# Differential attention with one key tile against three query tiles, two 64-row score matmuls in two banks, and an Exp up to 768 wide

### What is the reference?

```python
SEQ, PAST_LEN, N_HEADS, HEAD_DIM, V_DIM = 2048, 4096, 4, 64, 128   # CHUNK = 64

def alibi_slopes():
    return 2.0 ** (-8.0 * jnp.arange(1, N_HEADS + 1, dtype=F32) / N_HEADS)

def diff_attend(q, k, v, qpos, kpos, lam, mask):
    """q (B,Q,H,2,E), k (B,K,H,2E), v (B,K,H,V) -> (B,Q,H,V) = (softmax1 - lam*softmax2) v."""
    kk = k.reshape(k.shape[:3] + (2, HEAD_DIM))
    s = jnp.einsum('bqhme,bkhme->bhmqk', q.astype(F32), kk.astype(F32)) * (HEAD_DIM ** -0.5)
    dist = jnp.abs(qpos[:, None] - kpos[None, :]).astype(F32)
    s = s - alibi_slopes()[None, :, None, None, None] * dist
    if mask is not None:   # prompt: (kpos // CHUNK) <= (qpos // CHUNK); running streams: none
        s = jnp.where(mask, s, -jnp.inf)
    p = jax.nn.softmax(s, axis=-1)
    w = p[:, :, 0] - lam * p[:, :, 1]
    return jnp.einsum('bhqk,bkhv->bqhv', w, v.astype(F32))

def subln(o, g_subln, lam_init):
    return rmsnorm(o, g_subln) * (1.0 - lam_init)
```

### Which lines change?

- A prompt slot now holds one key tile against up to three query tiles (a first group of one tile, then five groups of three): 204 prompt slots. The two maps are two matmuls of 64 rows, one on partitions 0 to 63 and one on 64 to 127, up to 384 columns each, into two banks. Both read `qT` and `kT` where they are.
- The distance bias is a bias per key in the Exp, which is up to 2 x 384 columns wide. The part of the bias that depends on the query alone cancels in the softmax; for head 0, with the steepest slope, it is added by two more matmuls. Tiles on the diagonal get the correction by two matmuls.
- The padded copies (`vb`, six DMAs a head and the zero rows) are gone.
- Value matmuls are as before in number and size, and run two slots behind; six accumulators lie in two banks, and the first values of a group are held back by two slots behind the last of the group before.
- A slot of the running streams holds twice as much (36 slots), with 64-column matmuls of 64 rows per key tile and map, in place of 128-column ones against a zero-padded query.
- The end of a group on VectorE works on three accumulators at a time; there are 24 groups, each with its own norm rate on ScalarE.
- Buffers move: the attention's output goes over `qT`, `w_out` partly over `kT`, and the weights of the stages behind change places.

New lines of the core (the old functions are printed above; LAG is the distance in slots from Exp to values):

```diff
+    GROUPS = [(0, 1), (1, 3), (4, 3), (7, 3), (10, 3), (13, 3)]
     def slots(self):
...
         sample = []
         for s in range(2):
             for hp in range(2):
+                sample += [("s", s, hp, c, hh) for c in range(4) for hh in range(2)]
+                sample.append(("n", s, hp))
         order = []
+        prompt = [("p", h, g, kt) for h in range(4) for g, (a, m) in enumerate(self.GROUPS) for kt in range(a + m)]
+        for k, it in enumerate(prompt):
             order.append(it)
+            if k % 5 == 4 and k >= 9 and sample:
                 order.append(sample.pop(0))
         return order
-    LAG = 3
+    LAG = 2
+    RING = 6
+    def p_width(self, it):
+        h, g, kt = it[1:]
+        a, m = self.GROUPS[g]
+        off = max(0, kt - a)
+        return off, 128 * (m - off)
...
+    def value_steps(self):
+        order = self.slots()
+        at, plan, queue, last = {}, {}, [], None
+        n = 0
+        while len(at) < len(order):
+            if n - self.LAG >= 0 and n - self.LAG < len(order):
+                queue.append(n - self.LAG)
+            done = 0
+            while queue and done < 2:
+                it = order[queue[0]]
+                if it[0] == "p" and it[3] == 0 and last is not None and n < last + 2:
+                    break
+                k = queue.pop(0)
+                at[k] = n
+                plan.setdefault(n, []).append(k)
+                done += 1
+                if it[0] == "p" and it[3] == sum(self.GROUPS[it[2]]) - 1:
+                    last = n
+            n += 1
+        return order, at, plan
...
+    def pool_attn_bias(self, e):
+        G = self.G
+        e.iota(self.kbi[:, :], pattern=[[128, 16]], base=-13 * 128, channel_multiplier=1, allow_small_or_imprecise_dtypes=True
+               ).then_inc(G["a_stg"].sem, G["a_stg"].up("bias"))
+        G["a_stg"].wait_ge(e, "bias")
+        for h in range(4):
+            x = e.tensor_scalar(out=self.kb[:, 16 * h:16 * h + 16], in0=self.kbi[:, :], scalar1=-192.0 if h else 0.0, scalar2=SLOPES[h],
+                                op0=ALU.add, op1=ALU.mult)
+        x.then_inc(G["a_kb"].sem, G["a_kb"].up(0))
...
     def pe_scores(self, e, n, it):
+        G = self.G
+        pair = self.ps[2 * (n % 2)], self.ps[2 * (n % 2) + 1]
+        if n >= 2:
+            G["a_ex"].wait_ge(e, n - 2)
         if it[0] == "p":
+            h, g, kt = it[1:]
+            a, m_ = self.GROUPS[g]
+            off, w = self.p_width(it)
+            diag = kt >= a
+            q0 = h * T + (a + off) * 128
+            if diag:
                 for m in range(2):
+                    e.matmul(pair[m][:, 0:128], lhsT=self.idb[:, :], rhs=self.corr[:, h * 128:(h + 1) * 128], start=True, stop=False)
+            for c0, c1 in ((0, 128), (128, w)) if diag and w > 128 else ((0, w),):
+                for m in range(2):
+                    p = 64 * m
+                    x = e.matmul(pair[m][:, c0:c1], lhsT=self.kT[p:p + 64, h * T + kt * 128:h * T + kt * 128 + 128],
+                                 rhs=self.qT[p:p + 64, q0 + c0:q0 + c1], start=not diag, stop=h > 0 and c1 == w)
+            if h == 0:
+                for m in range(2):
+                    p = 64 * m
+                    x = e.matmul(pair[m][:, 0:w], lhsT=self.alkw[p:p + 64, :], rhs=self.alqw[p:p + 64, off * 128:off * 128 + w],
+                                 start=False, stop=True)
         elif it[0] == "s":
+            s, hp, c, hh = it[1:]
             h, ch = 2 * hp + hh, self.chunk_of(it)
             G["a_kput"].wait_ge(e, (ch, hh))
+            for m in range(2):
+                p = 64 * m
+                e.matmul(pair[m][:, :], lhsT=self.ALs[p:p + 64, :], rhs=self.raw(self.ABs, p, 64, h * 32 + c * 8, [[1, 8], [0, 64]]),
+                         start=True, stop=False)
+            for t in range(8):
+                o = hh * 1024 + t * 128
+                for m in range(2):
+                    p = 64 * m
+                    x = e.matmul(pair[m][:, t * 64:(t + 1) * 64], lhsT=self.kTc[ch % 2][p:p + 64, o:o + 128],
+                                 rhs=self.qT[p:p + 64, h * T + TP + 64 * s:h * T + TP + 64 * s + 64], start=False, stop=t == 7)
         else:
+            s, hp = it[1:]
+            G["a_qz"].wait_ge(e, 0)
+            for hh in range(2):
+                h = 2 * hp + hh
+                for m in range(2):
+                    p = 64 * m
+                    e.matmul(pair[m][0:64, hh * 64:(hh + 1) * 64], lhsT=self.ks[p:p + 64, h * 128 + 64 * s:h * 128 + 64 * s + 64],
+                             rhs=self.qT[p:p + 64, h * T + TP + 64 * s:h * T + TP + 64 * s + 64], start=hh == 0, stop=False)
+                for m in range(2):
+                    p = 64 * m
+                    x = e.matmul(pair[m][0:64, hh * 64:(hh + 1) * 64], lhsT=self.idb[p:p + 64, p:p + 64],
+                                 rhs=self.DNb[p:p + 64, h * 64:(h + 1) * 64], start=False, stop=hh == 1)
         x.then_inc(G["a_sc"].sem, G["a_sc"].up(n))
+    def unit(self, u):
+        return self.ps[4 + u // 3], u % 3 * 129
     def pe_values(self, e, n, order):
         G = self.G
         it = order[n]
+        p = self.P[n % self.RING]
         G["a_ex"].wait_ge(e, n)
         if it[0] == "p":
+            h, g, kt = it[1:]
+            a, m_ = self.GROUPS[g]
+            off, w = self.p_width(it)
+            k = h * 6 + g
+            if kt == 0 and k:
+                G["a_acc"].wait_ge(e, (k - 1, 0))
+            if h == 1 and g == 0:
                 G["s_gate"].wait_ge(e, 31)
+            for qi in range(off, m_):
                 for m in range(2):
+                    u = 2 * qi + m
+                    bank, o = self.unit(u)
+                    if kt == 0 and u == 3 and g > 1:
+                        G["a_acc"].wait_ge(e, (k - 1, 1))
+                    c = m * w + (qi - off) * 128
+                    x = e.matmul(bank[:, o:o + 129], lhsT=p[:, c:c + 128], rhs=self.v_prompt(kt, h), start=kt == 0 and u % 3 == 0,
+                                 stop=kt == a + qi and (u in (2, 5) or m_ == 1 and u == 1))
         elif it[0] == "s":
+            s, hp, c, hh = it[1:]
             ch = self.chunk_of(it)
+            if c == 0 and hh == 0:
                 if s * 2 + hp:
                     G["a_sacc"].wait_ge(e, s * 2 + hp - 1)
                 else:
                     G["s_ost"].wait_ge(e, 1)
             G["d_cv%d" % (ch % 2)].wait_ge(e, ch)
+            for t in range(8):
+                o = t * 258 + hh * 129
                 x = e.matmul(self.ps[6][:, hh * 129:hh * 129 + 129], lhsT=p[:, t * 128:(t + 1) * 128], rhs=self.vtc[ch % 2][:, o:o + 129],
+                             start=c == 0 and t == 0 and hh == 0, stop=False)
         else:
+            s, hp = it[1:]
+            for hh in range(2):
+                x = e.matmul(self.ps[6][:, hh * 129:hh * 129 + 129], lhsT=p[0:64, hh * 128:hh * 128 + 128], rhs=self.v_new(s, 2 * hp + hh),
+                             start=False, stop=hh == 1)
         x.then_inc(G["a_pv"].sem, G["a_pv"].up(n))
...
+                if n >= self.RING:
+                    G["a_pv"].wait_ge(e, n - self.RING)
                 if it[0] == "n":
+                    x = e.activation(out=self.raw(p, 0, 64, 0, [[64, 2], [128, 2], [1, 64]]), in_=self.raw(pt, 0, 64, 0, [[512, 2], [64, 2], [1, 64]]),
+                                     func=AF.Exp, scale=0.125)
+                elif it[0] == "s":
+                    x = e.activation(out=self.raw(p, 0, 128, 0, [[64, 2], [128, 8], [1, 64]]), in_=self.raw(pt, 0, 128, 0, [[512, 2], [64, 8], [1, 64]]),
+                                     func=AF.Exp, scale=0.125)
                 else:
+                    h, g, kt = it[1:]
+                    off, w = self.p_width(it)
+                    b = 16 * h + kt - self.GROUPS[g][0] + 13
+                    x = e.activation(out=self.raw(p, 0, 128, 0, [[w, 2], [1, w]]), in_=self.raw(pt, 0, 128, 0, [[512, 2], [1, w]]),
+                                     func=AF.Exp, bias=self.kb[:, b:b + 1], scale=0.125)
...
+    def dve_prompt_bank(self, e, it, n, half):
+        G = self.G
+        h, g = it[1:3]
+        k, m = h * 6 + g, self.GROUPS[g][1]
+        nu = 3 if m > 1 else 2
         d, v = self.den(h)
+        rc, pt = self.rc[k % 2][:, 4 * half:4 * half + nu], self.ps[4 + half]
         G["a_pv"].wait_ge(e, n)
+        e.reciprocal(out=rc, in_=self.raw(pt, 0, 128, d, [[129, nu]])).then_inc(G["a_d"].sem, G["a_d"].up((k, half)))
+        G["a_d"].wait_ge(e, (k, half))
+        if k >= 1:
+            G["a_ssq"].wait_ge(e, ("p", k - 1))
+        e.tensor_tensor(out=self.raw(self.nt, 0, 128, half * 384, [[128, nu], [1, 128]]), in0=self.raw(pt, 0, 128, v, [[129, nu], [1, 128]]),
+                        in1=self.raw(self.rc[k % 2], 0, 128, 4 * half, [[1, nu], [0, 128]]), op=ALU.mult
+                        ).then_inc(G["a_acc"].sem, G["a_acc"].up((k, half)))
+    def dve_prompt_end(self, e, it):
+        G = self.G
```

(75 more changed lines are left out.)

244 lines of the change are left out of this document (71 added, 173 removed).

### What did one profiled run look like?

One profiled execution on the slowest core, in us unless ns is written; L12 is line 12 of the kernel. 1 busy time (PEld: TensorE's weight loads), 2 busy tenths in 40 slices (PEclk: granted clock), 3 DMA queues, 4 the chain that ended last, 5 costly groups with the idle time before them and its releaser, 6 DMA issues.

```text
span 1943.2 us, 33031 instructions; the slowest of 8 cores (1924.8 to 1943.2 us)
## 1 busy us (share of the span) xinstructions
PE 1780.1 (92%) x11902; PEld 960.1 (49%) x11902; DVE 779.3 (40%) x1823; ACT 627.4 (32%) x1269; POOL 215.9 (11%) x295
## 2 busy tenths in 40 slices
PE   7899999999999898887988789967999999999997
PEld 3454445554454353575877534423444444555555
DVE  4322222442338967633787354123522223222233
ACT  4222211211222232566868334154211121111222
POOL 3112000110027011010110000000012200011000
PEclk8999999999999898789989899998999999999999
DMA  7677705553038336783775722063047770355222
GB/s 168 106 118 97 105 1 131 66 66 44 1 68 180 58 105 153 157 111 49 92 101 107 202 44 44 13 118 44 1 55 96 101 108 1 44 66 66 44 88 87
DMA packets 190877, 160.45 MB, mean 83 GB/s; under 512 B 16262, under 2 KB 174124, under 8 KB 190192
## 3 DMA queue, kind: packets, MB, share of 16 engines
q0 software_dynamic: 153248, 92.01, 35.5%
q1 hardware_dynamic: 37472, 66.33, 12.0%
HBM read 211.69 MB, written 33.59 MB: 126 GB/s over the span
## 4 chain that ended last, share of the span: by engine, by line
PE 75%; DVE 8%; ACT 5%; issue 4%; DMA 4%; POOL 3%; SPq 1%; DVEq 0%; ACTq 0%; POOLq 0%
PE pp L745 17%; PE pp L716 16%; PE pp L709 16%; PE pp L1911 6%; PE pp L2773 3%; PE pp L2332 3%; PE pp L2293 2%; ACT sq L575 2%; PE pp L889 2%; POOL s5et L1361 1%; PE pp L603 1%; DMA ktok<-ck 1%; PE pp L2305 1%; PE pp L2301 1%; DVE s5yt L1802 1%
## 5 line engine op out<-in xcount | busy, mean ns | idle before, releaser
L709 PE MATMUL pp<-xn,wg 128*128 128x512 bf16 (+1 forms) x1760 | 363.1, 348 | 7.5 <-DVE xn L611 4.3
L716 PE MATMUL pp<-xn,wu 128*128 128x512 bf16 (+1 forms) x1760 | 362.3, 349 | 1.9 <-DMA wu<-w_ffn_gu 1.9
L745 PE MATMUL pp<-h,wd 128*128 128x512 bf16 (+1 forms) x1760 | 333.7, 351 | 5.4 <-DVE h L816 3.8
L816 DVE TENSOR_TENSOR h<-pp,sg 128x512 bf16<-128x512 f32 (+1 forms) x220 | 134.4, 611 | 487.4 <-PE pp L716 458.9
L770 ACT ACTIVATE sg<-pp 128x512 bf16<-128x512 f32 (+1 forms) x220 | 117.3, 533 | 491.3 <-PE pp L709 481.8
L709 PEld LDWEIGHTS pp<-xn,wg 128*128 128x128 bf16 x1760 | 159.2, 98 | 174.6 <-issue 13.2
L745 PEld LDWEIGHTS pp<-h,wd 128*128 128x128 bf16 x1760 | 158.7, 99 | 173.2 <-issue 15.0
L716 PEld LDWEIGHTS pp<-xn,wu 128*128 128x128 bf16 x1760 | 159.8, 98 | 170.1 <-issue 5.8
L2392 ACT ACTIVATE P<-pp 128x512 bf16<-128x512 f32 (+1 forms) x352 | 182.3, 582 | 64.4 <-PE pp L2293 31.5
L835 DVE SCALAR_TENSOR_TENSOR hT<-pp,hT 128x512 f32<-128x512 f32 (+1 forms) x80 | 48.4, 610 | 240.0 <-PE pp L745 240.0
L668 POOL DMA_DIRECT2D wg<-w_ffn_gu x44 | 39.5, 899 | 851.2 <-PE pp L716 774.9
(11 more groups left out here) (337 smaller groups left out, 1888.2 us busy)
## 6 DMA issues: line engine op xcount, KB each, us to landing
wg<-w_ffn_gu POOLq DMA_DIRECT2D x44, 512.0 KB, 6.7
wu<-w_ffn_gu POOLq DMA_DIRECT2D x44, 512.0 KB, 8.4
hT<-hsc SPq DMA_DIRECT2D x4, 2176.0 KB, 19.6
xstg<-xp SPq DMA_DIRECT2D x16, 512.0 KB, 5.8
ktok<-ck POOLq DMA_DIRECT2D x16, 512.0 KB, 8.2
vtc<-cv POOLq DMA_DIRECT2D x16, 512.0 KB, 6.2
yp<-yst SPq DMA_DIRECT2D x16, 512.0 KB, 2.7
wd<-w_ffn_d POOLq DMA_DIRECT2D x22, 256.0 KB, 9.0
```

The lines of the kernel that those rows point to most:

```text
L709: m = e.matmul(pg[:, 0:w], lhsT=gv[:, kc, j * 128:(j + 1) * 128], rhs=self.fm(self.xn, kc, c0 - s0, c1 - s0, nc_), start=kc == 0, stop=kc ...
L716: m = e.matmul(pu[:, 0:w], lhsT=uv[:, kc, j * 128:(j + 1) * 128], rhs=self.fm(self.xn, kc, c0 - s0, c1 - s0, nc_), start=kc == 0, stop=kc ...
L745: m = e.matmul(pt[:, 0:w], lhsT=wv[:, hc, o * 128:(o + 1) * 128], rhs=self.fm(self.h1, hc, c0 - s0, c1 - s0, nc_), start=hc == 0, stop=hc ...
L816: e.tensor_tensor(out=self.fm(self.h1, hc, c0 - s0, c1 - s0, s1 - s0), in0=self.ps[2 * r + 1][:, 0:w], in1=self.sg[r][:, 0:w], op=ALU.mult ...
```

### How long did it take before?

| | before |
|---|---|
| median of 3 runs | 1949.31 us (1947.73 to 1950.15) |
| profiled execution, its own time | 1944.75 us |
| its span, slowest core (the others) | 1943.2 us (1924.8 to 1943.2) |
| busy over the span: TensorE, VectorE, ScalarE, GpSimd | 1780.1, 779.3, 627.4, 215.9 us |
| mean granted TensorE clock of that core | 0.961 |
| first and last value matmul of the prompt (L2332) | 805.2 and 1088.4 us |
| first matmul of the output projection on the chain | 1094.0 us |

### What happened to the run time?

Slower: a run takes 1.4% more time than it did.

The changed kernel takes 1976.7 us (median of 5 runs) against 1948.5 us for the kernel before on the same chips: a ratio of 1.0145, 95% interval 1.0129 to 1.0161. It is 28 us slower, where 48 us less were forecast. Here and in all later comparisons single executions in which one die ran at a lower clock are left out (with the one of them here the median is 1977.0 us); for one experiment this leaves two runs.

A forecast was written before the change was run, and what follows sets the result against it. TensorE set the pace and ScalarE would take over: 214 us busy plus 30 of waits made a stage of 245 us instead of 293, so 1949 - 48 = 1901 us, between 1884 and 1925 in 8 cases of 10.

The forecast's parts named there:

- the later stages stay as they are: Stages behind the attention stage, with moved weights: no change in time.
- its way to be slower: Attention stage: 24 group ends each stall TensorE 3 us on single-buffered accumulators, pairs don't overlap; 1965 us; slower overall 0.04.
- The gain that the prediction counted on: Prompt scores on TensorE: 76 us become about 38 as 64-row pairs overlap; TensorE's work falls from some 270 to about 215.
- a few us each: TensorE in the attention stage: corrections, head 0 rows and the running streams' wide bias matmuls save or cost this much.
- The price before: Prompt scores on TensorE before the change: 1088 matmuls of 128 columns at 70 ns, 76 us.
- the prediction's other case: Prompt scores: 64-row pairs don't overlap, TensorE stays the limit, only 15 to 25 us come back, near 1928; no chance given.
- ScalarE as the new limit: Attention stage: ScalarE takes over from TensorE with 214 us busy, plus 30 us of waits and tail.
- the prediction's line through widths: ScalarE's Exp: 0.81 ns a column and 180 fixed, from 598 ns for 512 columns and 390 for 256.
- The missing wait for cached keys: Start of the attention stage: without padded copies, 10 to 15 us of a 22.8 us wait for cached keys come back.
- the forecast's count: Attention stage: 245 us instead of 293, counted from 801 us, 4 us ahead of the first value matmul.

### Why was the prediction wrong?

The prediction was 1901 us, between 1884 and 1925, and faster with a chance of 0.94. The kernel became 28 us slower, 1976.7 against 1948.5 us.

**The main cause of the slowdown is where the running streams' slots stand in the list.** They were put after every fifth prompt slot (before: after every third of shorter slots), so they ended at prompt slot 184 of 204, 90% of the way, where they had ended at 77%. With them after every fourth, and nothing else changed, the kernel took 1949.8 us against 1976.7, a ratio to the kernel before of 1.0019 (1.0007 to 1.0032). This has two parts of like size:

- *The reload of `h`, 15 us.* The read of 8.7 MB of `h` back from DRAM goes over buffers of the running streams and so waits for their last turn. It was issued at 1059 us before, 35 us ahead of the output projection; after, it was issued at 1098 and landed at 1131, 19 us after the projection had begun. The projection took 101.1 us in place of 86.5, and 86.0 with the slots moved. The prediction said that the later stages stay as they are, and named the moved weights alone; what waits for the end of the running streams, which the change lets run later, it put at nothing without a reason.
- *Bank 7, 12 us of the attention stage.* Turning cached keys needs a bank which VectorE frees by a copy behind the end of a group (4.4 us in the place shown by the trace). With the slots as they were, the two met: TensorE stood still for up to 3.7 us, ScalarE for 31 us in all ahead of the running streams' Exp, and TensorE's granted clock from 897 us to the end of the stage was 0.89 where it had been 0.96 from 902 us before. Moving the slots brought the stage from 305.1 to 293.5 us and the clock to 0.95; with the slots left alone, putting the copy first in VectorE's order took 9 us off the kernel (two runs), and making VectorE's gate products short took 8. Only a part of this is waiting: in each of those two kernels TensorE's waits fell by some 4 us, and its busy time behind the gate by 7 and 6 us, with the clock up from 0.89 to 0.95 and 0.93. That VectorE's queue is the cause is shown by these two kernels; that all 12 us of the moved slots are bank 7 is read from the waits only (10.7 us became 0.5). The prediction had waits of the accumulators behind VectorE as its way to be slower; the trace shows TensorE waiting 1.4 us there. The queue was the right one, the buffer the wrong one.

**The gain that the prediction counted on does not exist, and that is its mis-sized term.** It said that the prompt's scores take 76 us of TensorE and that overlapping pairs of 64 rows halve them, so that TensorE falls from 270 to 215 us. The sum was short in itself: 270 less 38 is 232, and the other 17 us had only "a few us each" behind them. TensorE's busy time in the profile was 248 us before and 255 after.

- *The price before was too high.* 70 ns was the mean over a stretch that also holds 16 matmuls of 512 columns, 0.32 us each by their starts, and some stops. Four of 128 columns start 0.22 us ahead of the next four, so one takes 55 ns and the scores 60 us; halving them gives 30 us and not 38.
- *The overlap is real.* Two 64-row matmuls of 384 columns take 0.17 us together, so the prediction's other case, pairs that don't overlap and a kernel near 1928, is not what happened either.
- *The switch was not counted.* Between 64-row and 128-row weights TensorE loses 0.10 us each way. A wide slot goes scores, values, scores, and pays it twice: 0.27 + 0.45 = 0.72 us, where the same work in the form of before is 12 matmuls of 55 to 57 ns, some 0.67 us. The height of the weights changes 457 times in the stage after and 163 times before, so 46 and 16 us at 0.10 us each, an estimate from the traces: the 30 us more are what the overlap gives. With the slots moved, and the score matmuls over all 128 rows, the two of a slot one behind the other in place of side by side, the kernel took 1952.6 us against 1949.8: the overlap is worth 3 us at most. It gains 4 us in head 0, and behind the gate the kernel without it was 4 us shorter on the median core, at a higher granted clock (0.98 against 0.95), so those 4 us are not put down to the switches alone. The Trainium skill names the switch in TensorEngine Tiling (Array Packing), Key Properties: "Changing tiling mode (not just tile) drains the TensorE". The traces agree that a change costs time, 0.10 us here.

**ScalarE as the new limit: wrong.** The prediction put 214 us of work on it and expected it to take over. Its work was 224 us, as a bias read from a tile costs 89 ns an instruction; the prediction's line through widths without such a bias gave 802 ns for 768 columns, and 899 were measured (810 without the bias). The Trainium skill has this in ScalarE: Activation LUTs, What ACT_TABLE_LOAD costs, where each pointer operand adds some 93 ns; the trace agrees within 4 ns. But with the bias left out, 18 us less for ScalarE, the kernel fell by 3 us only. ScalarE was starved, not full.

**The missing wait for cached keys: right in kind, smaller in size.** The prediction expected 10 to 15 us back at the start of the stage, as a wait of 22.8 us for cached keys would go with the padded copies. The wait is gone from the chain; the reads land in 7.1 us (median) in place of 8.2. From the first value matmul to the gate's first matmul it is 65.7 us in place of 72.7, so 7 us came back. That the copies had made that one read slow was not tested alone; part of the gain went into the extra bias matmuls of head 0 (a wide pair puts 0.16 us between scores and values, so 8 us at most over its 51 slots, an estimate from the starts in the trace).

**What stays open.** With the slots moved, the copy first on VectorE, short gate products, a later turn of each group and no bias in the Exp, all at once, the kernel took 1933.9 us, still 33 us above the 1901 forecast. Its stage was 273 us, some 277 by the forecast's count, not 245. The switches are still in it. Two score buffers in place of four may hold the engines together as well: a slot of the running streams asks 1.1 us of TensorE (0.55 for scores, 0.56 for values, by their starts) and more with a turn of keys, while one Exp of 0.9 us is there to cover it. That was not tried by itself, as there is no bank left for a third pair.

### What carries over to other kernels?

Packing small matmuls by rows pays where many of the same kind follow each other; between full-height ones it pays a switch on both sides, so price the pattern scores, values, scores and not the pair. When work is regrouped, look for what waits for the end of the part that moves, even if it is a DMA for the next stage, and for what shares a bank with it. An engine that is busy for half of a stage can still set its pace by the order of its queue; ask what stands behind its longest uninterrupted run.

### What did the runs show of the hardware?

- Weights of 64 rows and weights of 128 rows: 0.10 us of TensorE lost at each change, in either direction, also ahead of turns and of the 64-row bias of the running streams (eight turns take 0.54 us ahead of 64-row weights and 0.45 ahead of 128-row ones).
- Two 64-row matmuls on different halves of the array, into two banks: 0.17 us for 384 columns each, so at no extra cost. Sixteen of 64 columns with their weights took 0.33 us.
- A bias per partition from a tile: 89 to 90 ns on each Exp at all three widths (899 against 810 ns at 768 columns, 685 against 596 at 512, 472 against 382 at 256).
- After stops of 2.4, 3.7 and 1.7 us (from 904, 966 and 1024 us on) TensorE's matmuls ran slowly for some 6, 15 and 9 us: twelve value matmuls took up to 1.4 us from start to start in place of 0.8, which is the lower of the two levels of the clock. So a stop cost more than its own length. The granted clock of the late part of the stage, 0.89, was 0.95 with the slots moved, and 0.95 with the bank's copy first.
